# The last expert pair's weights cut along the contraction instead of by expert

### What is the reference?

```python
def expert_block(args):
    xe, e = args
    return (jax.nn.silu(xe @ w_gate[e]) * (xe @ w_up[e])) @ w_down[e]
...
y = lax.map(expert_block, (xb, blk_e)).reshape(cap, d)
out = jax.ops.segment_sum(y.astype(jnp.float32) * w_buf[:, None], tok_buf, num_segments=t + 1)
```

### What was edited?

For the last pair of each expert loop (pair 15 of layer 0 and of layer 1) the two items of a projection are no longer one expert each. The first item has the first half of the contraction of both experts, the second item the second half. TensorE waits for the first item, does that half of the steps for both experts, then waits for the second. In down, whose output has two banks, both banks get the first half before either gets the second. Sizes, slots and the order of issue stay; a transfer now reads two runs of 8 KB for each partition where it read one of 16 KB.

```diff
--- before.py
+++ after.py
@@ -392,8 +392,12 @@
             moe_at.append(len(stream))
             for b in range(PAIRS):
                 for r, name in enumerate(("w_gate", "w_up", "w_down")):
+                    both = t[name][layer, 2 * b:2 * b + 2].rearrange("e (p k) n -> p e (k n)", p=P)
                     for half in range(2):
-                        put(("moe", layer, b, r, half), t[name][layer, 2 * b + half].rearrange("(p k) n -> p (k n)", p=P))
+                        if b == PAIRS - 1:
+                            put(("moe", layer, b, r, half), both[:, :, half * 2 * D:(half + 1) * 2 * D])
+                        else:
+                            put(("moe", layer, b, r, half), both[:, half, :])
         second_at = len(stream)
         IN_CHUNKS = [(c, min(512, C_GATE - c)) for c in range(0, C_GATE, 512)]
         IN_ORDER = (0, 1, 3, 2, 4, 5, 6, 7)
@@ -715,6 +719,34 @@
                                                    slot_cols(w, k * step + c0), start=(k == 0), stop=(k == depth - 1))
                     return ins
 
+                def by_steps(outs, lhs, arrived, depth, step):
+
+                    for part in range(2):
+                        w, sem_, value = arrived[part]
+                        pe.wait_ge(sem_, value)
+                        for c, out_bank in enumerate(outs):
+                            for k in range(part * depth // 2, (part + 1) * depth // 2):
+                                for half in range(2):
+                                    a = half * 2 * D + (k - part * depth // 2) * step + c * 512
+                                    ins = nc.tensor.matmul(out_bank[half * CAP:(half + 1) * CAP, :], lhs[:, k, half * CAP:(half + 1) * CAP],
+                                                           slot_cols(w, a), start=(k == 0), stop=(k == depth - 1))
+                    return ins
+
+                def last_block(b, j, arrived):
+
+                    pe.wait_ge(s_xtA, b + 1)
+                    pe.wait_ge(s_xtD, b + 1)
+                    by_steps([banks[2]], XT[j], arrived[0], KD, HID).then_inc(s_g, 1)
+                    by_steps([banks[3]], XT[j], arrived[1], KD, HID).then_inc(s_u, 1)
+                    pe.wait_ge(s_act, b + 1)
+                    for k in range(4):
+                        ins = nc.tensor.transpose(banks[4][:, k * P:(k + 1) * P], AC[j].rearrange("p (n k) -> p k n", k=4)[:, k, :], ident)
+                    ins.then_inc(s_at, 1)
+                    pe.wait_ge(s_atc, b + 1)
+                    pe.wait_ge(s_yA, b + 1)
+                    pe.wait_ge(s_yD, b + 1)
+                    by_steps([banks[5], banks[6]], AT[j], arrived[2], 4, D).then_inc(s_y, 1)
+
                 def block(b, j, arrived, turn_next):
 
                     pe.wait_ge(s_xtA, b + 1)
@@ -749,6 +781,9 @@
                             last_use[n] = (used, b + 1)
                     if b == 1:
                         slot_map(layer, (0, LAT if layer == 1 else NT), True, True)
+                    if b == PAIRS - 1:
+                        last_block(b, b % 2, arrived)
+                        continue
                     block(b, b % 2, arrived,
                           (lambda: turn((b + 1) % 2, 16 * ((b + 1) // 2 + 1))) if b + 1 < PAIRS else lambda: None)
 
@@ -2582,8 +2617,11 @@
                     sp.wait_ge(*last_use[before_in_slot[n]])
                 if dst is None:
                     for i in range(2):
-                        sp.dma_start(EIGHTH[i], src[:, 2 * D * i:2 * D * (i + 1)]).then_inc(w_in[slot], 16)
+                        part = src[:, 2 * D * i:2 * D * (i + 1)] if len(src.shape) == 2 else src[:, i, :]
+                        sp.dma_start(EIGHTH[i], part).then_inc(w_in[slot], 16)
                     return
+                if name[0] == "moe" and len(src.shape) == 3:
+                    dst = dst.rearrange("p (e n) -> p e n", e=2)
                 sp.dma_start(dst, src).then_inc(w_in[slot], 16)
 
             def load_expert(layer, r, n, e, s_we):
```

### What did one profiled run look like?

The page is one execution under the profiler, slowest core; times in us unless marked ns, Lnnn a source line. Parts: engine busy times, 40 slices in busy tenths (PEclk is TensorE's granted clock), DMA queues, the critical chain, the costliest instruction groups (busy, mean ns, idle before and its releaser), DMA issues.

```text
span 2207.4 us, 19447 instructions
## 1 busy us (share of the span) xinstructions
PE 1886.1 (85%) x7753; PEld 876.0 (40%) x7753; DVE 639.1 (29%) x1436; ACT 399.4 (18%) x821; POOL 133.3 (6%) x180
## 2 busy tenths in 40 slices
PE   6999978877877886886987787885799999999998
PEld 2444443323332323463333333332345554445553
DVE  1257553000000005774210000001363332362332
ACT  2146301000000003160100000001212231122220
POOL 1001002000000002000100000000100000100000
PEclk8999988999999998998999999998899999999999
DMA  9766248999999998333999999995733333733331
GB/s 367 295 254 251 106 162 311 427 427 426 427 426 424 427 410 329 140 134 137 390 427 427 425 425 426 426 426 205 263 109 115 124 115 114 256 114 118 114 115 57
DMA packets 104702, 611.08 MB, mean 277 GB/s; under 512 B 13163, under 2 KB 15483, under 8 KB 71709
## 3 DMA queue, kind: packets, MB, share of 16 engines
q1 hardware_dynamic: 87440, 572.52, 64.2%
q0 software_dynamic: 16592, 35.16, 4.7%
q10 hardware_dynamic: 576, 2.10, 0.3%
HBM read 596.38 MB, written 33.62 MB: 285 GB/s over the span
## 4 chain that ended last, share of the span: by engine, by line
PE 59%; DMA 30%; DVE 6%; SPq 2%; ACT 1%; issue 1%; POOL 0%; DVEq 0%; POOLq 0%; ACTq 0%
DMA ring<-in_w_up 18%; PE bank L714 14%; PE bank L933 12%; PE bank L794 5%; PE bank L947 5%; DMA ring<-in_w_gate 4%; PE bank L1011 4%; DMA big<-in_w_up 4%; PE bank L1178 3%; PE bank L858 2%; PE bank L670 2%; DMA big<-in_w_gate 1%; PE bank L658 1%; PE bank L567 1%; DMA ring<-in_w_qkv 1%
## 5 line engine op out<-in xcount | busy, mean ns | idle before, releaser
L714 PE MATMUL bank<-ring,big 128*64 128x512 f32 x2480 | 639.7, 633 | 143.3 <-DMA ring<-in_w_gate 65.0
L714 PEld LDWEIGHTS bank<-ring,big 128*64 128x64 f32 x2480 | 221.3, 145 | 504.1 <-issue 473.3
L933 PE MATMUL bank<-ring,big 128*128 128x512 f32 (+1 forms) x640 | 282.2, 590 | 0.0
L714 PE MATMUL bank<-big 128*64 128x512 f32 x496 | 186.9, 616 | 31.0 <-DMA big<-in_w_gate 9.0
L2049 DVE TENSOR_TENSOR big<-big,bank 128x512 f32<-128x512 f32 x32 | 22.0, 688 | 599.3 <-PE bank L714 599.3
L933 PEld LDWEIGHTS bank<-ring,big 128*128 128x128 f32 x640 | 117.5, 190 | 126.2 <-issue 126.1
L794 PE MATMUL bank<-ring,big 128*128 128x512 f32 x320 | 142.6, 605 | 2.2 <-ACT big L1222 2.1
L947 PE MATMUL bank<-ring,big 128*128 128x512 f32 x256 | 113.2, 599 | 4.2 <-ACT big L1196 4.2
L1196 ACT ACTIVATE big<-bank 128x512 f32<-128x512 f32 (+1 forms) x86 | 47.9, 574 | 343.7 <-PE bank L794 102.7
L714 PEld LDWEIGHTS bank<-big 128*64 128x64 f32 x496 | 58.0, 141 | 116.8 <-issue 108.6
L2055 DVE COPY big<-bank 128x512 f32<-128x512 f32 x32 | 22.1, 692 | 257.3 <-PE bank L714 257.3
(11 more groups left out here) (372 smaller groups left out, 1887.3 us busy)
## 6 DMA issues: line engine op xcount, KB each, us to landing
ring<-in_w_up SPq DMA_DIRECT2D x52, 2048.0 KB, 26.5
ring<-in_w_down SPq DMA_DIRECT2D x52, 2048.0 KB, 27.3
ring<-in_w_gate SPq DMA_DIRECT2D x51, 2048.0 KB, 27.6
ring<-in_w_in SPq DMA_DIRECT2D x26, 2048.0 KB, 7.8
ring<-in_w_ada SPq DMA_DIRECT2D x24, 2048.0 KB, 12.5
big<-in_w_gate SPq DMA_DIRECT2D x9, 2048.0 KB, 27.0
big<-in_w_up SPq DMA_DIRECT2D x8, 2048.0 KB, 26.7
big<-in_w_down SPq DMA_DIRECT2D x8, 2048.0 KB, 27.8
```

Of the source, the lines that this page charges most:

```text
L714: ins = nc.tensor.matmul(bank[half * CAP:(half + 1) * CAP, :], lhs[:, k, half * CAP:(half + 1) * CAP], slot_cols(w, k * step + c0), start= ...
L933: ins = nc.tensor.matmul(u[:, 0:cols], HT2[:, k, tile * P:(tile + 1) * P], w[:, 0:KD * cols].rearrange("p (k n) -> p k n", k=KD)[:, k, :], ...
```

### What were the times without the change?

| quantity | value |
|---|---|
| median of three runs | 2212.6 us (2207.86 to 2216.82) |
| span of the profiled execution | 2207.4 us |
| time of the profiled execution's kernel, lowest run | 2207.86 us |
| TensorE matmuls busy | 1886.1 us, 85% |
| HBM read | 596.38 MB |
| DMA rate in the middle of the expert loops | 424 to 427 GB/s |
| expert matmuls (line 714) | 342.2 to 826.7 us and up to 1527.8 us |
| layer 0, last down items issued | 787.15 us, and 9.34 us after it at the latest |
| layer 0, gate's last matmul of the last pair starts | 804.04 us |
| layer 1, last up items issued | 1479.17 to 1479.98 us |
| layer 1, last down items issued | 1487.97, 1488.34 and 1488.81 us |

### What did the forecast say?

The weight stream, about 427 GB/s, sets the pace through most of both expert loops, then a serial tail follows. Gains of 4 to 5 us in layer 0 and about 3 in layer 1 sum to 7.5, giving 2205 us, range 2197 to 2213.

### Faster or slower?

The kernel needs nearly the same time, 0.26% less.

| quantity | before | after |
|---|---|---|
| median of 20 timed runs each | 2211.88 us | 2204.61 us |
| range of the runs | 2206.52 to 2217.82 us | 2201.98 to 2212.51 us |
| span of the profiled execution | 2207.4 us | 2204.6 us |
| TensorE matmuls busy | 1886.1 us | 1887.8 us |
| packets of the weight stream's queue | 87440 | 88848 |

The ratio of after to before is 0.9974, 95% interval 0.9966 to 0.9982: faster by 5.8 us, between 4.0 and 7.5 us. In the experiments the ratio is to runs of the kernel before that were taken together with them.

A forecast was written before the change was run, and what follows sets the result against it.

The forecast's parts named there:

- The layer 0 tail: End of layer 0's expert loop: up ends 4.4 to 5.2 us earlier, down near 822 instead of 826.7, gaining 4 to 5.
- The layer 1 tail: End of layer 1's expert loop: up ends near 1514.5 instead of 1517.9, down near 1524.5; about 3 us gained.
- Both gains lie on the chain: Both layers' gains lie on the chain into the result's store and the gather; their sum is 7.5 us.
- the store in layer 0: Behind layer 0's experts: the store shares DMA engines with the next loads and may give some gain back; no size given.
- The way to the other side: Last pairs: split transfers 3% slower or halves landing together, short TensorE waits keep clock low; about 2215 us; slower 0.03.

### Why was the prediction right, and which step was off?

**Main cause.** The change is 0.26% faster (ratio 0.9974, interval 0.9966 to 0.9982, about 5.8 us) because in the last pair TensorE does half of up and half of down while the second item of each is still under way, and both projections stand on the serial tail of each expert loop. With the same transfers and the same order of matmuls, but TensorE waiting for both items before it starts, the ratio was 0.9998 (0.9988 to 1.0008): the gain is gone. It takes up and down together: up's cut alone measured 1.0009, down's alone 0.9995, the two without gate's 0.9964.

The measured median of 2204.61 us lies 0.4 us from the forecast 2205 us. Part of that is luck: the forecast took 7.5 us off a median, the two medians differ by 7.3 us, but the ratio of the runs puts the gain at 5.8 us.

**The layer 0 tail: right.** The prediction had half of up and half of down run ahead of their last landings, and put down's end at 822 us instead of 826.7, with up done 4.4 to 5.2 us earlier. The trace has up's last matmuls ending at 812.56 instead of 817.34 and down's at 822.54 instead of 826.72. Part of this is clock. Before, TensorE waited 3.91 us ahead of up, and up's first 3.5 us then ran at a granted clock of 0.53; after the change it waited 1.35 us and ran at 1.00, in the same slice of the span. Before:

```profile
808.50:812.00 3.50, 3.46 (x10) 1.32 (x12) 0.00 (x0) 0.00 (x0) 0.00 (x0) 0.53 1.01 428
```

After:

```profile
808.50:812.50 4.00, 3.59 (x16) 1.06 (x16) 0.00 (x0) 0.00 (x0) 0.00 (x0) 1.00 1.00 420
```

(The columns are window, length, busy PE, PEld, DVE, ACT and POOL, then granted clock, DMA share and GB/s.) The two levels, 0.5 and 1.0 of 2.4 GHz, are the cold and the warm state that the Trainium skill describes in "TensorE: Matmul & The Clock Gate", Part 1: the default is throttled, and activity releases it. The trace agrees, with 8.80 us for a projection that starts at the low level and 7.1 us for one at the high level. The length of the wait alone doesn't say which it will be: behind a wait of 2.63 us gate took 8.78 us in layer 1 of the kernel before and 7.09 us in the kernel with only up cut.

**The layer 1 tail: right.** About 3 us were forecast. Down ended at 1522.64 us instead of 1527.75. The chain of before:

```profile
1520.65 7.10 PE bank L714 x32
...
1528.55 3.66 DMA y_d<-big
```

Of these 5.1 us some 1.8 were there before the last pair began (its up items were issued at 1477.35 instead of 1479.17), so the tail gave 3.3 us. The traces give no ground for putting the 1.8 us down to layer 0's gain: with layer 1 alone changed, and layer 0 as before, the same items were issued at 1477.16. In that kernel the stretch from TensorE's first matmul behind up's second landing to down's end was 13.5 us, against 17.0.

**Both gains lie on the chain: only in part.** This is the step that was off. The prediction added the two gains up as if both reached the end. 4.2 and 3.3 us at the end of the two downs make the 7.5 us of its sum, and the timed gain is 5.8 us, with an interval that just reaches 7.5. So the timed runs don't exclude the full sum; the traces show that part of it is given back, in both layers. The prediction named the store in layer 0 as the place. There the store took what it did (8.36 us, 8.25 before). It was layer 1's store that took longer: 4.53 us instead of 3.66. The traces divide the same way: 4.33 to 4.61 us in the three kernels whose layer 1 started both up and down early (the change, layer 1 alone, up and down without gate), 3.65 or 3.66 us in the five others. Why it takes longer there stays open.

In layer 0 it was the gather behind the store that took longer: its two transfers for the first tile landed 8.44 us after the second one's issue, where that was 5.53 us before. These are the lines of the chain of before:

```profile
827.52 8.25 DMA y_d<-big
...
837.94 5.53 DMA big<-y_d,dest_i
```

That leaves 1.2 us of the 4.2 at the landing (842.31 instead of 843.47). It isn't one trace's chance: from the first gather's issue to the next weight load, which waits for the gathers, it took 11.7 to 12.3 us in the three kernels whose layer 0 started both up and down early (the change, layer 0 alone, up and down without gate), and 9.2 to 10.0 us in the five others. A load was late there too: TensorE waited for the last of the modulation weights that the stream brings behind the experts, which it did not do before. The changed kernel:

```profile
841.28 3.44 PE L571 MATMUL bank<-ring,small 128*2 128x512 f32 x16 [4.03 <-DMA ring<-in_w_ada]
```

The other two kernels with the early start in both projections of layer 0 waited 4.30 and 3.91 us at this place. In these three the matmul behind that wait began 32.4 us after TensorE's first on up's second item; in the three other kernels that waited here, for 0.34 to 1.24 us, it began 30.7 to 31.4 us after. In the changed kernel the last load and the first gather ended almost together, at 841.3 and 842.3 us. The cause stays open: that one or a few of the 16 DMA engines were behind with both would fit, as the whole moved 16 GB/s from 843 to 845 us while the gathers were still awaited, but no view here shows the engines one by one, and nothing was tried. Nor did the timed runs settle how much of layer 0's gain is lost: with layer 0 alone changed the ratio was 0.9987 (0.9977 to 0.9997), which holds both 1.3 and 4.2 us.

In the one pair of traces more was lost further behind layer 1, by the clock. The first projection of the stage behind the experts had its 16 matmul records in 10.06 us after the change and in 8.59 before, as TensorE stayed at the low level for longer. The windows of the changed kernel, then of before:

```profile
1555.70:1561.80 6.10, 6.02 (x7) 2.50 (x8) 1.13 (x1) 0.03 (x1) 3.94 (x7) 0.51 1.01 237
```

```profile
1560.00:1563.40 3.40, 3.31 (x5) 1.52 (x6) 1.14 (x1) 0.04 (x1) 3.40 (x7) 0.55 1.14 300
```

The other traces have between 8.5 and 9.8 us for the same projection, with no order by what was changed, so this looks like part of the spread between executions and not like a cost of the change. It is why the two spans differ by only 2.8 us: 1.8 us ahead of the last pair of layer 1, plus 3.3 in its tail, less 0.8 in the store and gather (down's end 5.1 us earlier, the gather's landing 4.3), less 1.5 at the low clock.

**The way to the other side: not taken.** The prediction's way to a slower kernel had the split transfers 3% slower or their halves landing together, and the clock kept low by more short waits. In layer 1 the two up items were waited for 4.9 us apart, as far as one item of 2 MB takes at 427 GB/s. The issue of down's last two split pieces held the sync engine for 4.00 and 2.44 us there, 0.43 us each before, with no later landing to be seen. The kernel that has the split transfers without the early start was at 0.9998. Waits did cost clock in some of the kernels. With up alone cut, down waited 4.62 us, began at 0.50 and took 9.92 us, and the gain in up was gone. With layer 0 alone changed, up's second half took 5.25 us behind a wait of 2.33 us, where the change had 3.65 behind 1.35.

### What carries over to other kernels?

Where a stream of weights sets the pace, cut the last items so that each lets every consumer do part of its work, and look first at the compute that stands behind the last landing: here half a projection of up and half of down per layer. Cut every step of that tail whose data come in close behind: up alone won nothing (1.0009), since down then waited for its own data and, in its trace, lost the clock as well, while both gave 0.9964. A gain ahead of a shared resource has to be followed to the next wait; of 4.2 us at the end of layer 0's experts, the trace kept 1.2 behind the gather, and layer 1's store took back 0.9.

### What did the runs show of the hardware?

A stream of weights doesn't end at once. At the end of layer 1's stream, before the change, the rate fell from 431 GB/s at 1498.5 us over 205 at 1506 to 49 at 1516.5, with none of the stream's loads issued since 1489. The slices of this row of the DMA view are 1.5 us long, from 1470 us on; the row DMA above it is the mean busy share of the 16 engines in tenths:

```profile
DMA  9999999999999999999998764443332100000004
GB/s 431 415 434 429 421 421 437 415 431 426 426 415 448 415 426 442 404 437 410 431 393 355 298 284 205 180 197 158 153 131 120 49 27 5 0 0 11 0 11 167
```

The row shows the mean and not each engine. The Trainium skill states in "DMA: Bandwidth & Descriptors", section "Why a DMA increments its semaphore by 16 and not by 1", what would give such a slope: the engines of one transfer finish independently, and only the full 16 means that all data have landed. The trace agrees as far as it goes: down's last piece landed 31.6 us after its issue, near 1520.4, when most of the bandwidth had long been free.

The second finding is the spread between executions. The 20 timed runs of the kernel before lie between 2206.5 and 2217.8 us, and the profiled executions reach the last pair of layer 0 up to 8 us apart. That is more than the whole effect, so here one pair of traces gives the mechanism and the durations within a stage, and only many runs give the size. What can be read from single traces is a duration that falls into two groups over eight kernels, as that of layer 1's store does.
